# Rewriting the task order of all stages of a hybrid encoder step, with finer waits, identity products on TensorE and two more weight places

**Profile.** How to read it: one execution, slowest core, us unless ns; L and a number is a source line. 1 busy time by engine, 2 the same in 40 slices (tenths; PEclk the granted TensorE clock), 3 DMA queues, 4 the chain that set the end, 5 groups by cost and what they waited for, 6 DMA issues and landing times.

```text
span 3155.8 us, 51966 instructions; the slowest of 8 cores (3124.8 to 3155.8 us)
## 1 busy us (share of the span) xinstructions
PE 2966.1 (94%) x15844; PEld 1398.7 (44%) x15844; DVE 1652.4 (52%) x3246; ACT 1028.9 (33%) x1825; POOL 943.2 (30%) x1139
## 2 busy tenths in 40 slices
PE   4899999989999899999999899999999899998987
PEld 2444444434444444444444444444444444444443
DVE  3656541366536636475455735566364744557155
ACT  3322321164413235132532325222351325322141
POOL 1111126236254324231431314213242224213132
PEclk9789999999999999999999999999999999999998
DMA  9577787557774444435444465544444354444433
GB/s 213 100 177 165 146 182 153 133 142 160 160 239 160 160 140 161 160 121 174 147 151 143 137 204 164 157 148 160 150 152 140 127 177 151 154 139 145 144 122 119
DMA packets 140571, 487.44 MB, mean 154 GB/s; under 512 B 17808, under 2 KB 18320, under 8 KB 139280
## 3 DMA queue, kind: packets, MB, share of 16 engines
q1 hardware_dynamic: 116032, 401.64, 39.0%
q0 software_dynamic: 22544, 82.06, 14.6%
q10 hardware_dynamic: 1728, 0.41, 0.1%
HBM read 466.83 MB, written 79.09 MB: 173 GB/s over the span
## 4 chain that ended last, share of the span: by engine, by line
PE 82%; DVE 6%; DMA 5%; issue 3%; ACT 2%; POOL 2%; SPq 0%; DVEq 0%; POOLq 0%; ACTq 0%
PE ps L1099 17%; PE ps L1123 9%; PE ps L1048 7%; PE ps L971 7%; PE ps L980 7%; PE ps L955 7%; PE ps L1056 7%; PE ps L1072 7%; PE ps L1064 3%; PE ps L1087 3%; DMA ring<-wpan 2%; PE ps L912 2%; DMA ring<-wbf 2%; PE ps L1024 1%; DVE tmp L1512 1%
## 5 line engine op out<-in xcount | busy, mean ns | idle before, releaser
L1099 PE MATMUL ps<-hT,ring 128*128 128x512 bf16 (+1 forms) x2816 | 615.4, 380 | 9.1 <-ACT hT L1184 6.4
L1099 PEld LDWEIGHTS ps<-hT,ring 128*128 128x128 bf16 x2816 | 275.5, 99 | 336.6 <-issue 19.1
L1558 DVE SCALAR_TENSOR_TENSOR tmp<-ps,fwt,tmp 128x511 f32<-128x511 f32 x352 | 263.0, 748 | 202.7 <-POOL tmp L1740 147.0
L1048 PE MATMUL ps<-hT,ring 128*128 128x512 bf16 x1536 | 339.9, 381 | 1.2 <-DMA ring<-wpan 1.2
L1523 DVE TENSOR_TENSOR tmp<-tmp,ps 128x512 f32<-128x512 f32 x128 | 88.2, 689 | 420.9 <-PE ps L1064 214.1
L1123 PE MATMUL ps<-ring,gbuf 128*128 128x512 bf16 x1144 | 250.7, 379 | 1.8 <-DVE tmps L1558 1.2
L955 PE MATMUL ps<-hT,ring 128*128 128x512 bf16 x1024 | 236.7, 391 | 10.9 <-DVE mv L1318 7.4
L1056 PE MATMUL ps<-hT,ring 128*128 128x512 bf16 x1024 | 234.2, 382 | 4.4 <-DMA ring<-wbf 4.4
L971 PE MATMUL ps<-ring,hT 128*128 128x512 bf16 x1024 | 232.3, 386 | 4.1 <-DMA ring<-wpan 3.0
L980 PE MATMUL ps<-hT,ring 128*128 128x512 bf16 x1024 | 231.9, 386 | 0.0
L1294 ACT ACTIVATE tmp<-ps,fwt 128x512 f32<-128x512 f32 x176 | 136.3, 776 | 293.1 <-PE ps L1099 230.7
(11 more groups left out here) (208 smaller groups left out, 4221.7 us busy)
## 6 DMA issues: line engine op xcount, KB each, us to landing
ring<-wbf SPq DMA_DIRECT2D x576, 512.0 KB, 3.7
ring<-wpan POOLq DMA_DIRECT2D x94, 512.0 KB, 8.9
wbf<-ring SPq DMA_DIRECT2D x94, 512.0 KB, 8.3
yp<-xa POOLq DMA_DIRECT2D x30, 512.0 KB, 3.6
xa<-xp SPq DMA_DIRECT2D x28, 512.0 KB, 11.5
ring<-wmod POOLq DMA_DIRECT2D x24, 512.0 KB, 11.3
rs_o<-S_p SPq DMA_DIRECT2D x16, 512.0 KB, 7.0
seqrow<-grow SPq DMA_DIRECT2D x6, 1024.0 KB, 8.9
```

The lines of the kernel that those rows point to most:

```text
L1048: i = t.matmul(ps[:, 0:T], lhsT=wk[:, kc * 256 + off:kc * 256 + off + 128], rhs=h[:, kc, 0:T], start=kc == 0, stop=kc == 7)
L1099: i = t.matmul(ps[:, t0:T], lhsT=wf[:, kc * 256 + off:kc * 256 + off + 128], rhs=h[:, kc, t0:T], start=kc == 0, stop=kc == 7)
L1558: v.scalar_tensor_tensor(out=y[:, o + 2 - k:o + L], in0=fa[:, o:o + L - 2 + k], scalar=fwt[:, f, k:k + 1], in1=y[:, o + 2 - k:o + L], op0= ...
```

**Starting point.**

| what | value |
|---|---|
| time, median of 3 | 3163.24 us (3157.26 to 3163.53) |
| the profiled execution's own time | 3157.36 us |
| its span (slowest core, core 0) | 3155.8 us |
| spans of the 8 cores | 3124.8 to 3155.8 us |
| granted TensorE clock, core 0; others | 0.972; 0.973 to 0.983 |
| PE (TensorE matmul) busy | 2966.1 us, 94% |
| DVE / ACT / POOL busy | 52% / 33% / 30% |
| DMA engines busy, queue with most | q1: 39.0% of 16 engines' span |
| chain that ended last | PE 82%, DVE 6%, DMA 5%, issue 3% |

**Reference program.**

```python
D_MODEL = 1024; BATCH = 16; SEQ = 2048; DEC_BATCH = 16; DEC_SEQ = 32
CHUNK = 64; N_RET_HEADS = 4; D_FF = 2816     # q, k 256 wide a head, v, g 512

def _trunk(x, c, pos, ret_state, conv_state, ffn_state, p):
    x = _layer_norm(x, ln_in_g, ln_in_b)
    sh_t, sc_t, g_t, sh_c, sc_c, g_c = split(c @ w_mod + b_mod, 6)
    h = x * (1.0 + sc_t) + sh_t
    # token mixer
    q, k, v, g, b_gate, c_gate, x_in, gate_ret, gate_conv = split(h @ w_in)
    o, s_new = retention(rotary(q), rotary(k) * dk ** -0.5, v, state, log_g)
    y_ret = (silu(g) * head_norm(o)) @ w_o_ret
    conv_out, hist_new = causal_dwconv(c_gate * x_in, conv_hist, conv_w, conv_b)
    y_conv = (b_gate * conv_out) @ w_o_conv
    mix = (sigmoid(gate_ret) * y_ret + sigmoid(gate_conv) * y_conv) @ w_out + b_out
    x = _layer_norm(ALPHA * x + g_t * mix, ln1_g, ln1_b)
    h2 = x * (1.0 + sc_c) + sh_c
    # ConvFFN
    a, gb = split(h2 @ w_up, 2)
    a_conv, fh_new = causal_dwconv(a, ffn_hist, ffn_conv_w, ffn_conv_b)
    ffn = (gelu(a_conv) * gb) @ w_down + b_down
    x = _layer_norm(ALPHA * x + g_c * ffn, ln2_g, ln2_b)
    return x, s_new, hist_new, fh_new
# run for the prompt (16 x 2048 tokens) and for the sample (16 x 32 tokens, with past states)
```

**Modification.**

- The generated order of the first period and the lists of the later passes are replaced by explicit lists, in which tasks of all kinds are permuted. The normalizing tasks (AN, AX, AV, EN, EX, EV) stand at places of their own, where before they followed their transposes.
- A new task W runs a number of 128-column products of the identity matrix with itself into a bank that is free; its results are used by nothing. It stands nine times, with 16 to 70 products, 301 in all: six in the first period and three in the last pass.
- In pass 0 the scaling of the first norm waits for a quarter of the conditioning at a time (MA in four parts), and Q waits for two of the eight chunks at a time. V of head 0 waits for each block of rows by itself. In passes 0 and 7 the second norm's roots are made for one block at a time.
- The ring has two more places from the third pass on, in memory of the sample pass that is then free.
- The two segments of the sample pass in F are done by one instruction where two were used.
- In the last pass the additions of GO move to GpSimd (but for the last block), half of the last norm's statistics is taken early, G of the first half stands among the last F tasks, all results are scaled by VectorE and stored in two halves, and the last block's norm skips ScalarE.

```diff
 NS = 6
+MORE = 2
...
-def y_on_pool(P, b):
-    return P.idx != NP - 1 or b < 2
+def y_on_pool(P):
+    return P.idx != NP - 1
+
+
+def last_rows(P, b):
+
+    return P.idx == NP - 1 and b == 3
+
+
+def mix_norms(P, a):
+
+    return [a] if P.smp or P.idx in (0, NP - 1) else [a, a + 1]
...
+FIRST = [
+    ("M", "A", 0), ("AS", "A", 0), ("AS", "A", 1), ("AN", "A", 0), ("M", "A", 4), ("AS", "A", 2), ("AS", "A", 3), ("M", "A", 1), ("AN", "A", 1),
+    ("AR", "A", 0), ("AN", "A", 2), ("AT", "A", 0), ("AT", "A", 1), ("M", "A", 5), ("M", "A", 2), ("AT", "A", 2), ("MA", "A", (0, 0)), ("AN", "A", 3),
+    ("AT", "A", 3), ("MA", "A", (0, 1)), ("AV", "A", 0), ("M", "A", 6), ("M", "A", 3), ("M", "A", 7), ("AV", "A", 1), ("MA", "A", (0, 2)), ("AV", "A", 2),
...
+    ("W", "B", (1, 24)), ("AT", "B", 2), ("AV", "B", 1), ("AV", "B", 2), ("AT", "B", 3), ("AV", "B", 3), ("AX", "A", 0), ("SG", "A", 0), ("Q", "B", 0),
+    ("Q", "S", 0), ("QR", "B", 0), ("AX", "A", 1), ("AX", "A", 2), ("V", "B", 0), ("QR", "S", 0), ("R1", "A", 0), ("R2", "A", (0, 0)), ("AX", "S", 0),
+    ("SO", "A", 0), ("R2", "A", (0, 1)), ("M", "A", 8), ("ON", "A", (0, 0)), ("ON", "A", (0, 1)), ("R1", "B", 0), ("M", "A", 9), ("V", "S", 0),
...
+    ("D", "B", 7), ("SR", "S", 0), ("D", "S", 7), ("E", "A", (0, 0)), ("E", "A", (1, 0)), ("W", "A", (2, 45)), ("E", "A", (0, 1)), ("ES", "A", 0),
+    ("ER", "A", 0), ("E", "A", (2, 0)), ("E", "A", (1, 1)), ("ES", "A", 1), ("ER", "A", 1), ("E", "A", (3, 0)), ("E", "A", (2, 1)), ("EN", "A", 0),
+    ("E", "A", (3, 1)), ("ES", "A", 2), ("ER", "A", 2), ("EN", "A", 1), ("ES", "A", 3), ("ER", "A", 3), ("EN", "A", 2), ("E", "S", 0), ("ET", "A", 0),
...
+    ("EX", "A", 1), ("EV", "A", 2), ("EX", "A", 2), ("E", "B", 3), ("ET", "A", 3), ("EV", "A", 3), ("EX", "A", 3), ("ES", "S", 0), ("ES", "B", 0),
+    ("ES", "B", 1), ("ER", "B", 0), ("ES", "B", 2), ("ES", "B", 3), ("ER", "B", 2), ("W", "A", (3, 36)), ("F", "A", 0), ("EN", "B", 0), ("EN", "B", 1),
...
 LATER_HEADS = [
-    ("R2", "P", (0, 0)), ("ON", "P", (0, 0)), ("R2", "P", (0, 1)), ("ON", "P", (0, 1)), ("V", "P", 2), ("R1", "P", 1), ("END", "B", 0), ("OT", "P", 0),
-    ("Q", "P", 2), ("QR", "P", 2), ("SG", "P", 2),
-    ("R2", "P", (1, 0)), ("ON", "P", (1, 0)), ("R2", "P", (1, 1)), ("ON", "P", (1, 1)), ("V", "P", 3), ("R1", "P", 2), ("END", "B", 2), ("OT", "P", 1),
-    ("OUT", "B", 0), ("Q", "P", 3), ("QR", "P", 3), ("SG", "P", 3),
-    ("R2", "P", (2, 0)), ("ON", "P", (2, 0)), ("R2", "P", (2, 1)), ("ON", "P", (2, 1)), ("OUT", "B", 1), ("C", "P", 0), ("R1", "P", 3), ("C", "P", 1), ("OT", "P", 2),
-    ("OUT", "B", 2), ("C", "P", 2),
-    ("R2", "P", (3, 0)), ("ON", "P", (3, 0)), ("R2", "P", (3, 1)), ("ON", "P", (3, 1)), ("C", "P", 3), ("OUT", "B", 3), ("C", "P", 4), ("C", "P", 5), ("AL", "N", 0),
-    ("OT", "P", 3), ("C", "P", 6), ("C", "P", 7)]
+    ("ON", "P", (0, 0)), ("R2", "P", (0, 0)), ("ON", "P", (0, 1)), ("R2", "P", (0, 1)), ("V", "P", 2), ("OT", "P", 0), ("R1", "P", 1), ("END", "B", 0),
+    ("Q", "P", 2), ("QR", "P", 2), ("SG", "P", 2), ("R2", "P", (1, 0)), ("ON", "P", (1, 0)), ("ON", "P", (1, 1)), ("R2", "P", (1, 1)), ("OUT", "B", 0),
+    ("Q", "P", 3), ("R1", "P", 2), ("OT", "P", 1), ("V", "P", 3), ("END", "B", 2), ("QR", "P", 3), ("SG", "P", 3), ("R2", "P", (2, 0)), ("R2", "P", (2, 1)),
+    ("ON", "P", (2, 0)), ("OUT", "B", 1), ("ON", "P", (2, 1)), ("R1", "P", 3), ("C", "P", 0), ("OT", "P", 2), ("C", "P", 1), ("R2", "P", (3, 0)),
+    ("C", "P", 2), ("ON", "P", (3, 0)), ("R2", "P", (3, 1)), ("ON", "P", (3, 1)), ("OUT", "B", 2), ("C", "P", 3), ("OUT", "B", 3), ("C", "P", 4),
+    ("C", "P", 5), ("C", "P", 6), ("AL", "N", 0), ("C", "P", 7), ("OT", "P", 3)]
...
-    ("SR", "N", 0), ("V", "N", 0), ("EN", "P", 0), ("EN", "P", 1), ("SG", "N", 0), ("ET", "P", 0), ("ET", "P", 1), ("EN", "P", 2), ("EN", "P", 3),
...
-    ("Q", "N", 1), ("QR", "N", 1), ("SG", "N", 1), ("R1", "N", 0),
-    ("G", "P", (1, 0)), ("G", "P", (1, 1)), ("G", "P", (1, 2)), ("G", "P", (1, 3)), ("G", "P", (1, 4)), ("G", "P", (1, 5)), ("GO", "P", 1), ("SR", "N", 1)]
...
+    ("D", "P", 0), ("SL", "N", 0), ("SL", "N", 1), ("D", "P", 1), ("SL", "N", 2), ("AS", "N", 0), ("AS", "N", 1), ("D", "P", 2), ("AS", "N", 2),
+    ("AS", "N", 3), ("AR", "N", 0), ("D", "P", 3), ("D", "P", 4), ("D", "P", 5), ("AN", "N", 0), ("SL", "N", 3), ("AX", "N", 0), ("AN", "N", 1),
+    ("AT", "N", 0), ("AV", "N", 0), ("D", "P", 6), ("AT", "N", 1), ("AV", "N", 1), ("AX", "N", 1), ("D", "P", 7), ("AN", "N", 2), ("AN", "N", 3),
+    ("AX", "N", 2), ("AT", "N", 2), ("AV", "N", 2), ("AT", "N", 3), ("AV", "N", 3), ("E", "P", 0), ("AX", "N", 3), ("ES", "P", 0), ("E", "P", 1),
+    ("ES", "P", 1), ("V", "N", 0), ("ER", "P", 0), ("E", "P", 2), ("ES", "P", 2), ("E", "P", 3), ("EN", "P", 0), ("EN", "P", 1), ("ES", "P", 3),
+    ("ER", "P", 2), ("SG", "N", 0), ("ET", "P", 0), ("EV", "P", 0), ("SR", "N", 0), ("EX", "P", 0), ("ET", "P", 1), ("EV", "P", 1), ("EX", "P", 1),
+    ("EN", "P", 2), ("EN", "P", 3), ("V", "N", 1), ("EX", "P", 2), ("ET", "P", 2), ("EV", "P", 2), ("ET", "P", 3), ("EV", "P", 3), ("Q", "N", 0),
...
+    ("G", "P", (0, 1)), ("Q", "N", 1), ("QR", "N", 1), ("G", "P", (0, 2)), ("G", "P", (0, 3)), ("G", "P", (0, 4)), ("G", "P", (0, 5)), ("GO", "P", 0),
+    ("SG", "N", 1), ("R1", "N", 0), ("G", "P", (1, 0)), ("G", "P", (1, 1)), ("G", "P", (1, 2)), ("SR", "N", 1), ("G", "P", (1, 3)), ("G", "P", (1, 4)),
+    ("G", "P", (1, 5)), ("GO", "P", 1)]
...
+    ("E", "P", 1), ("E", "P", 2), ("ES", "P", 1), ("ER", "P", 0), ("E", "P", 3), ("ER", "P", 1), ("EN", "P", 0), ("EN", "P", 1), ("W", "P", (6, 30)),
+    ("ET", "P", 0), ("ES", "P", 2), ("EN", "P", 2), ("ER", "P", 2), ("EV", "P", 0), ("FH", "P", 0), ("W", "P", (7, 24)), ("ET", "P", 1), ("EV", "P", 1),
+    ("ET", "P", 2), ("ES", "P", 3), ("ER", "P", 3), ("F0", "P", 0), ("EN", "P", 3), ("EV", "P", 2), ("W", "P", (8, 20)), ("ET", "P", 3), ("F0", "P", 1),
...
+    ("F", "P", 17), ("F", "P", 18), ("F", "P", 19), ("G", "P", (0, 0)), ("G", "P", (0, 1)), ("F", "P", 20), ("G", "P", (0, 2)), ("G", "P", (0, 3)),
+    ("F", "P", 21), ("G", "P", (0, 4)), ("G", "P", (0, 5)), ("GL", "P", 0), ("GL", "P", 1), ("GO", "P", 0), ("GO", "P", (1, 0)), ("END", "P", 0),
+    ("GO", "P", (1, 1)), ("END", "P", 1), ("OUT", "P", 0), ("GL", "P", 2), ("GO", "P", (1, 2)), ("OUT", "P", 1), ("GL", "P", 3), ("END", "P", 2),
+    ("GO", "P", (1, 3)), ("END", "P", 3), ("OUT", "P", 2), ("OUT", "P", 3)]
...
+    free_after = {NS: ORDER.index(("G", SMP, (1, 5))), NS + 1: ORDER.index(("R2", PROMPT[2], (0, 0)))}
...
+            ends_at = {s: END_TASK[v] for s, v in enumerate(inside[:NS])}
+            for s in free_after:
+                ends_at[s] = END_TASK[inside[s]] if s < len(inside) else free_after[s]
+            slot = min(ends_at, key=lambda s: (ends_at[s], s))
+            assert BEGIN_TASK[u] > ends_at[slot]
+            loads_at[ends_at[slot]].append(u)
+            if slot < len(inside):
+                old, inside[slot] = inside[slot], u
+            else:
+                old = None
+                assert slot == len(inside) and not first(u)
+                inside.append(u)
         slot_of.append(slot)
         before.append(old)
...
+    def coming(self):
+
+        b = self.turn % 8
+        while b in self.held:
+            b = (b + 1) % 8
+        return b, self.tile_in.get(b)
...
-            return ring[:, SLOT[u], :]
+            if SLOT[u] < NS:
+                return ring[:, SLOT[u], :]
+            return side[:] if SLOT[u] == NS else xas[:].bitcast(BF16)
...
-                    sp.wait_ge(wbf_out[SLOT[old]], kept_stores(old))
-                sp.wait_ge(pe_done, pe.at("pan", old))
+                if old is None:
+                    if SLOT[u] == NS:
+                        sp.wait_ge(pe_done, pe.at("ffn", 8, 1, 0))
+                    else:
+                        sp.wait_ge(ys_out, 16)
+                else:
+                    if kept(old):
+                        sp.wait_ge(wbf_out[SLOT[old]], kept_stores(old))
+                    sp.wait_ge(pe_done, pe.at("pan", old))
...
+                if kind == "W":
+
+                    b, before = banks.coming()
+                    bank_free(before)
+                    for _ in range(a[1]):
+                        t.matmul(psb[b][:, 0:128], lhsT=idb[:], rhs=idb[:], start=True, stop=True)
...
-                    if a == 0:
+                    if a == 0 and p:
...
+                                if p == a == which == e == 0 and kc % 2 == 0:
+                                    t.wait_ge(dve_done, dve.at("hTc", kc // 2, 2))
+                                    t.wait_ge(act_done, act.at("hTc", kc // 2, 3))
...
+                        if a == 0 and p:
+                            block_ready(P, 0, rb)
...
+                elif kind == "AV" and p == 0:
+
+                    s.wait_ge(dve_done, dve.at("mA", 0, a))
+                    for b in (1, 3):
+                        s.wait_ge(pe_done, pe.at("hT", 0, 0, b))
```

(126 more changed lines are left out.)

143 lines of the change are left out of this document (41 added, 102 removed), and 76 rows, old and new, of tables (FIRST, LAST_REST, LATER_REST).

**After the run.** Change in run time: -4.2%.

The changed kernel takes 0.9582 of the time of the kernel before (95% interval 0.9547 to 0.9616), by executions of 3022.0, 3027.1 and 3029.0 us. In some executions of both kernels the cores of one die run at a lower clock throughout; these are left out of every comparison here. The profiled execution took 3022.03 us, with a span of 3020.4 us on its slowest core, against 3155.8 us before: 135.4 us less. The spans of the eight cores now lie between 3016.2 and 3020.4 us, where they lay between 3124.8 and 3155.8 us: from quickest core to quickest core the gain is 108.6 us.

A forecast was written before the change was run, and what follows sets the result against it. TensorE was taken as the bound, busy 2966 us of 3155.8 us. Gains of 20 (first period), 18 (later passes) and 10 us (end) made -48 us, less 5 us for new waits -43 us: 3120 us, range 3080 to 3158 us.

The forecast's parts named there:

- The same bytes have to arrive, so there is little in the first 45 us: First period, up to 45 us: TensorE works 8 us with DMA engines 0.98 busy; little gain expected, no size given.
- 20 of 69 us come back in the first period: From 45 to 160 us and around the second norm: 20 of 69 us of idle time and lowered clock taken back.
- Identity products hold the clock: First period's waits: identity products keep the clock up, and finer waits shorten them; together they take back 20 us.
- 3 us a pass in the heads: Heads of passes 2 to 7: conv tasks between the last head's parts cover some waits, 3 us a pass, 18 us.
- The larger ring adds next to nothing: Weight ring in the later passes: next to no gain, as waits for reloaded panels are short there.
- 10 us at the end: Last pass's second norm and last 31 us: per-block roots, identity products and half stores give 10 us.
- 5 us for new waits: Allowance of 5 us against the gain, for new waits where the orders put panels and banks closer together.
- tasks met too early as the way to a slower kernel: Later passes: Q amid G, products ahead of ready work; 6 us a pass, half the gains lost, about 3175 us; slower 0.13.

**Why the direction was right and the size was not.**

**What made the kernel faster.** The forecast was a gain of 43 us, and the spans differ by 135.4 us. The gain came, in the main, from new places of tasks in the list, which took TensorE's waits away and with them the slow products behind the waits. TensorE's idle time fell from 190 to 95 us, and its products ran for less long at the lowered clock. Three old lists, put back one at a time into the changed kernel, cost 49.6 us (later passes' heads), 47.7 us (first period) and 13.0 us (last pass behind its heads), 110.3 us of the 135.4 us between the two spans. The shorter end behind the last product (18.1 to 13.5 us) is another 4.6 us. The sum takes it that the three add up, which no run with two of them put back tests. Counted between the quickest cores, the three are 48.7, 32.5 and 10.0 us of a gain of 108.6 us.

**What is left is not isolated.** The other 20.5 us (12.8 us between the quickest cores) belong to the finer waits, the identity products, the single instruction for the sample pass in F and the slowest core, and no run takes the first or the third of these away. The slowest core's part shows in the spread: the kernel before had cores of 3124.8 to 3155.8 us, the changed kernel's lie within 4.2 us. In the same execution of the kernel before, the third pass's up products began at 1209.25 us on core 0 and at 1184.60 us on core 3. From 110 to 240 us cores 0 and 1 were at a granted clock of 0.81 and core 3 at 0.99 (core 0, then core 3):
```profile
110.00:240.00 130.00, 125.27 (x769) 58.70 (x767) 73.78 (x175) 38.13 (x65) 18.43 (x38) 0.81 0.75 164
110.00:240.00 130.00, 119.42 (x846) 59.55 (x845) 79.50 (x196) 41.37 (x71) 18.44 (x38) 0.99 0.81 179
```
By an estimate from the first row, 125.27 x 0.18, this is 23 of the 24.7 us between them. What starts the stretch at 0.81 no run isolates, and this part of the gain is not the same each time: beside four of the later runs the kernel before took 3142.5 to 3147.3 us, where it took 3148.8 to 3163.5 us beside the changed kernel. With the identity products alone in the kernel before it stood on cores 0 and 1 again (0.81 and 0.80); with the old first order built on the finer waits and the products it was on no core, in one profiled execution each.

**"The same bytes have to arrive, so there is little in the first 45 us": right.** TensorE was busy 11.2 us there in place of 8.1, and the DMA engines' share was 0.95 after 0.98.

**"20 of 69 us come back in the first period": the step that failed, by its size.** The forecast took 69 us of idle time and lowered clock from two stretches and cut them to less than a third, with no row to say so. With the old order of that period put back into the changed kernel, 47.7 us were lost. The 69 us were not exact either: the clock's part was taken of the whole stretches, idle time included (93.9 us of work, and not 115, give 16 us in place of 20), and the stretch between the two went unpriced. From 160 to 360 us the kernel before idled 10.8 us at a clock of 0.93:
```profile
160.00:360.00 200.00, 189.17 (x1239) 91.73 (x1237) 108.18 (x278) 65.46 (x112) 28.22 (x60) 0.93 0.75 158
```
In the changed kernel it idled 6.6 us there at 0.99. From 45 to 160 us the clock went from 0.83 to 0.96, and from 560 to 700 us, around the second norm, TensorE's idle time went from 19.7 to 8.3 us. Idle time and clock came back together.

**"Identity products hold the clock": wrong as the cause.** Left out of the changed kernel they cost 5 us at most (3026.8 and 3027.3 us against 3022.0 to 3029.0), and the clock was 0.97 from 45 to 160 us and 1.00 from 160 to 360 us. Put alone into the kernel before they gave a ratio of 1.0011 (0.9970 to 1.0052), although the clock around the second norm rose from 0.90 to 0.96. They fill a wait and leave its end where it was. Behind the wait that ends at 1420.46 us in the kernel before, the granted clock was 0.50 (1.2 GHz) for 3.6 us, and pairs of 128x512 products took 1.06 us there and 0.59 us at full clock. The Trainium skill ("TensorE: Matmul & The Clock Gate", section "What's actually happening") says that the throttled clock is the default and that activity releases it. The trace agrees as to the products after a wait, but filling nine waits was not what kept the clock here.

**"3 us a pass in the heads": the other step that failed, by its size.** The forecast expected conv tasks put between the last head's parts to cover some of two waits. A pass gave 7.8 us, and the old list put back cost 49.6 us over six passes. The two waits of that place summed to 5.8 us and the clock behind them to 5 us; the forecast took back 3 of these 10.8 us. In truth both waits vanished and one of 1.2 us came. Part of the cause could be read in the page before. VectorE's conv steps had a mean of 1053 ns for 128x512 elements, where a like step of the up stage, which takes one input from PSUM, took 748 ns. Over one pair of them GpSimd was running two instructions of 2.35 and 2.60 us (the task OUT, a part of the last norm), and the pair took 4.83 us in place of 1.61 us. Before and after:
```profile
L1512 DVE SCALAR_TENSOR_TENSOR tmp<-tmp,cwt 128x512 f32<-128x512 f32 x128 | 134.8, 1053 | 94.3 <-ACT tmp L1270 57.5
L1576 DVE SCALAR_TENSOR_TENSOR tmp<-tmp,cwt 128x512 f32<-128x512 f32 x128 | 107.7, 841 | 107.9 <-POOL tmp L1766 48.3 <-ACT tmp L1312 40.9 <-POOL uh L1771 5.8
```
The Trainium skill ("SBUF — State Buffer", section "Who interferes with whom") says that a VectorE instruction with two SBUF inputs contends with a GpSimd instruction that reads SBUF, and that the order of issue decides which of them blocks. The trace agrees: GpSimd began first, at 1413.68 us, and the pair begun at 1414.49 us took 4.83 us in place of 1.61 us. Moving the one GpSimd task back into that place made the changed kernel 34 us slower (span 3054.5 us). Moving it away in the old list gained 14 us only (span 3055.9 us after 3070.0 us), as VectorE still made the mid state (the head's retention state that TensorE multiplies next) after a conv task's steps, and TensorE then waited 4.44 us for it. So the collision is shown by both moves, and that the rest of the 49.6 us lies in the place of the mid state is read from the trace alone.

**"The larger ring adds next to nothing": right.** With the two more places left out the span was 3021.7 us, and no core waited over 0.5 us for a reloaded panel.

**"10 us at the end": too small.** The last pass's list gave 13.0 us and the shorter end 4.6 us.

**"5 us for new waits", and tasks met too early as the way to a slower kernel: not seen.** The Q products, which now stand amid the down products, had no wait over 1.1 us on any core. TensorE's waits fell on every core, on core 0 from 169.3 to 79.3 us.

**What to carry to other kernels.**

A wait of TensorE is to be priced with the slow products behind it, and then to be followed into the queue of the engine that releases it: the place of one task in that queue, or another engine's task that lies over it, set it in the later passes here. An instruction whose mean is well over that of others of its shape is a sign of such an overlap, and it can be read before any run (here 1053 ns, with a median of 753 ns and a longest of 2646 ns). Discounts on a term need a row too, and where the slowest core sets the time, the spread of the cores is itself a term of the sum.

**What the runs showed of the hardware.**

- Two GpSimd instructions on 128x1024 f32 (2.35 and 2.60 us) stretched a pair of VectorE instructions with two SBUF inputs from 1.61 to 4.83 us. In the four kernels with that overlap the mean of the 128 conv steps was 1053 or 1054 ns, and in the six without it 841 ns. The median was 752 or 753 ns in all ten, and other pairs, such as one of 3.51 us in the changed kernel, were still stretched.
- In the kernel before, the granted clock of cores 0 and 1 stood at 0.81 from 110 to 240 us; 32 products of 128x512 took 8.40 us there, four times alike between 123 and 207 us, and 6.91 us at 1.00. So the clock was steady between its two levels of 1.2 and 2.4 GHz, and no mixture of them. The Trainium skill ("TensorE: Matmul & The Clock Gate", section "Seeing it yourself") tells of a limiter that takes the whole die to 13/16 of the full clock; here cores 2 and 3 of the same die were at 0.97 and 0.99 at the time, and the measurement decides.
- 301 identity products in nine waits moved the kernel before by nothing measurable (ratio 1.0011, 0.9970 to 1.0052), although on core 1 TensorE was busy 5.5 us longer from 45 to 160 us and its clock from 600 to 685 us was 0.96 in place of 0.90.
